# Mixer steps reordered at five waits, and expert weights fetched in 12 KB runs

**Profile.** How to read it: one execution, slowest core, us unless ns; L and a number is a source line. 1 busy time by engine, 2 the same in 40 slices (tenths; PEclk the granted TensorE clock), 3 DMA queues, 4 the chain that set the end, 5 groups by cost and what they waited for, 6 DMA issues and landing times.

```text
span 2133.6 us, 30232 instructions
## 1 busy us (share of the span) xinstructions
PE 1698.9 (80%) x13286; PEld 1328.2 (62%) x13286; DVE 825.1 (39%) x1292; ACT 639.4 (30%) x959; POOL 103.7 (5%) x100
## 2 busy tenths in 40 slices
PE   7988799999987899996998866755657876746464
PEld 7977789999986889995676543423323544313141
DVE  4686456555686356552624330100102532101011
ACT  5673435545674335432211120000001331000001
POOL 6000000005000000000001000000000000000000
PEclk9998999999998899997999988979878998888796
DMA  6342345546433345545222099999999148999996
GB/s 221 134 139 80 125 142 179 183 154 207 143 111 100 109 153 179 183 138 172 98 79 79 2 360 406 401 406 403 404 405 321 57 161 312 403 406 401 406 401 249
DMA packets 212907, 480.76 MB, mean 225 GB/s; under 512 B 6049, under 2 KB 116968, under 8 KB 212713
## 3 DMA queue, kind: packets, MB, share of 16 engines
q1 hardware_dynamic: 211561, 476.27, 60.8%
q0 software_dynamic: 800, 1.44, 0.4%
q10 hardware_dynamic: 416, 1.11, 0.2%
HBM read 477.76 MB, written 1.05 MB: 224 GB/s over the span
## 4 chain that ended last, share of the span: by engine, by line
PE 61%; DMA 19%; DVE 11%; ACT 4%; SPq 2%; issue 2%; ACTq 0%; DVEq 0%
PE psum L509 10%; PE psum L510 9%; PE psum L511 9%; DMA more_ring<-in_exp_w_down 8%; DMA more_ring<-in_exp_w_up 7%; PE psum L1320 5%; PE psum L972 4%; PE psum L1341 3%; DMA ring<-in_exp_w_up 3%; PE psum L1139 3%; PE psum L658 2%; PE psum L987 2%; DVE ring_lo L2033 2%; SPq L142 2%; PE psum L1303 1%
## 5 line engine op out<-in xcount | busy, mean ns | idle before, releaser
L2033 DVE TENSOR_TENSOR ring_lo<-ring,w_hi 128x1024 fp32r<-128x1024 f32 (+1 forms) x236 | 277.0, 1186 | 300.9 <-ACT w_hi L1452 300.5
L1452 ACT ACTIVATE w_hi<-ring 128x1024 fp32r<-128x1024 f32 (+3 forms) x268 | 264.0, 1000 | 315.1 <-PE psum L511 299.7
L509 PE MATMUL psum<-xT_hi,w_hi 128*128 128x256 f32 x736 | 215.9, 293 | 4.4 <-DVE xT_lo L2075 3.1
L1341 PE MATMUL psum<-more_ring,low 128*32 128x512 f32 x576 | 121.2, 796 | 118.1 <-DMA more_ring<-in_exp_w_down 76.8
L1320 PE MATMUL psum<-more_ring,xT 128*32 128x256 f32 x1920 | 158.3, 399 | 70.1 <-DMA more_ring<-in_exp_w_up 39.1
L510 PE MATMUL psum<-xT_lo,w_hi 128*128 128x256 f32 x736 | 211.6, 287 | 0.0
L511 PE MATMUL psum<-xT_hi,ring_lo 128*128 128x256 f32 x736 | 211.3, 287 | 0.0
L1320 PEld LDWEIGHTS psum<-more_ring,xT 128*32 128x32 f32 x1920 | 85.0, 113 | 136.7 <-DMA more_ring<-in_exp_w_up 51.8
L509 PEld LDWEIGHTS psum<-xT_hi,w_hi 128*128 128x128 f32 x736 | 144.9, 197 | 9.8 <-DVE xT_lo L2075 3.9
L509 PE MATMUL psum<-x_hi,w_hi 128*128 128x256 f32 x512 | 143.5, 280 | 3.8 <-DVE x_lo L1994 3.8
L510 PEld LDWEIGHTS psum<-xT_lo,w_hi 128*128 128x128 f32 x736 | 144.9, 197 | 0.1
(11 more groups left out here) (409 smaller groups left out, 3026.7 us busy)
## 6 DMA issues: line engine op xcount, KB each, us to landing
more_ring<-in_exp_w_down SPq DMA_DIRECT2D x48, 1536.0 KB, 21.1
more_ring<-in_exp_w_gate SPq DMA_DIRECT2D x40, 1536.0 KB, 19.2
more_ring<-in_exp_w_up SPq DMA_DIRECT2D x40, 1536.0 KB, 19.1
ring<-in_w_in SPq DMA_DIRECT2D x26, 1536.0 KB, 6.6
ring<-in_exp_w_gate SPq DMA_DIRECT2D x24, 1536.0 KB, 19.1
ring<-in_exp_w_up SPq DMA_DIRECT2D x24, 1536.0 KB, 18.9
ring<-in_w_up SPq DMA_DIRECT2D x20, 1536.0 KB, 7.1
ring<-in_w_down SPq DMA_DIRECT2D x16, 1536.0 KB, 6.8
```

The lines of the kernel that those rows point to most:

```text
L509: pe.matmul(o, w[0], x[0], start=start, stop=False, skip_group_check=shared)
L1341: last = pe.matmul(y[32 * e:32 * e + 32, b, :], k.ehidT[:, e, c, 32 * j:32 * j + 32], k.ring.view(("dn2", i, g, e, r0))[:, r, b * 512:(b + ...
L1452: a.activation(hi, u, ACT.Copy).then_inc(*k.whi.up(n))
L2033: eng.tensor_tensor(lo, u, hi.bitcast(F32), ALU.subtract).then_inc(*k.wlo(n).up(n))
```

**Old kernel.**

| What | Value |
|---|---|
| Median of 3 runs | 2134.41 us (2132.69 to 2135.57) |
| The profiled execution | 2134.79 us, span 2133.6 us |
| Busy share of the span | PE 80%, PEld 62%, DVE 39%, ACT 30%, POOL 5% |
| Chain that ended last | PE 61%, DMA 19%, DVE 11%, ACT 4% |
| First stack, layers 0 and 1 | about 0 to 1070 us; PE busy 485.86 and 486.24 us of 535 each |
| Expert layers | about 1240 to 1620 us and 1760 to 2110 us; 394 to 403 GB/s in most of it |
| DMA | 480.76 MB, mean 225 GB/s |

**Task.**

```python
def hybrid_mixer(h, w_in_l, qn, kn, lb, onorm, w_sb_l, w_dsa_l, w_hg_l, w_out_l):
    ... = jnp.split(h @ w_in_l, _split_points(), axis=-1)
    y_sb = stick_breaking_attention(...).reshape(B, T, W_SB) @ w_sb_l
    ...
    y_dsa = dsa_attention(q, k, dv, q_i, k_i, iw).reshape(B, T, W_DSA) @ w_dsa_l
    o = hgrn2(heads(hq, N_HG), heads(hf, N_HG), heads(hi, N_HG), lb.reshape(N_HG, HG_DK))
    o = rms_norm(o, onorm) * jax.nn.silu(heads(hg, N_HG))
    y_hg = o.reshape(B, T, W_HV) @ w_hg_l
    mixed = jax.nn.sigmoid(g_sb) * y_sb + jax.nn.sigmoid(g_dsa) * y_dsa + jax.nn.sigmoid(g_hg) * y_hg
    return mixed @ w_out_l

def expert_choice_ffn(xn, w_router, w_gate, w_up, w_down):
    cap = EC_CAPACITY_FACTOR * T // N_EXPERTS          # 32 tokens for each of 16 experts
    aff = jax.nn.softmax((xn @ w_router).astype(jnp.float32), axis=-1)
    g, idx = lax.top_k(jnp.swapaxes(aff, 1, 2), cap)
    xg = xn[bidx, idx]
    hid = jax.nn.silu(jnp.einsum('becd,edf->becf', xg, w_gate)) * jnp.einsum('becd,edf->becf', xg, w_up)
    y = jnp.einsum('becf,efd->becd', hid, w_down) * g[..., None].astype(xn.dtype)
    return jnp.zeros_like(xn).at[bidx, idx].add(y)
```

**Patch.** Expert units are now read so that partition p takes four (gate, up) or three (down) rows of the weights that lie one behind the other: one run of 12 KB a partition. The rows of a product are then in another order, so the gather of tokens takes every fourth column of `xn`, the gains come in that order from a new small tensor `xg_gain` loaded once, and the 768 hidden columns are taken with a stride of three (12 bytes) as the moving operand, so that the down product finds them. The number of matmuls, their shapes and the bytes loaded stay. In the mixers of the first stack, TensorE does half of the first branch ahead of two small steps; ScalarE splits some weight pieces earlier; VectorE does some splits, selections and branch sums at other places of its order.

```diff
--- before.py
+++ after.py
@@ -133,13 +133,19 @@
...
 
-    def load(self, sp, key, src, rows, cols):
+    def load(self, sp, key, src, rows, cols, runs=False):
         s = self.order.pop(0)
...
         self.was[s], self.now[key] = key, (s, rows, cols)
-        sp.dma_start(self.view(key), src.rearrange("(c p) n -> p c n", p=P)).then_inc(*self.landed[s].up(key, by=16))
+        if runs:
+            t, at = self.places[s]
+            to, of = t[:, at, 0:rows * cols], src.rearrange("(p c) n -> p (c n)", c=rows)
+        else:
+            to, of = self.view(key), src.rearrange("(c p) n -> p c n", p=P)
+        sp.dma_start(to, of).then_inc(*self.landed[s].up(key, by=16))
 
...
@@ -353,6 +359,8 @@
...
         self.iota = r.take("iota", [P, CAP])
+        self.xg_gain = r.take("xg_gain", [P, DEPTH, ND])
         self.mainT = r.take("mainT", [P, ND, T])
...
@@ -883,10 +891,10 @@
...
     T_("g2")
+    pe.wait_ge(*ps.act("sbv", l, 2).at("sbv", l, 2))
+    pe_branch(k, l, 0, 3, k.oT, 0)
     pe_hg_small(k, l, 1)
     pe_hg_small(k, l, 2)
-    pe.wait_ge(*ps.act("sbv", l, 2).at("sbv", l, 2))
-    pe_branch(k, l, 0, 3, k.oT, 0)
     pe_branch(k, l, 0, 3, k.oT, 1)
...
@@ -1300,7 +1308,9 @@
...
         for tt in range(NT):
-            last = pe.matmul(o[:, d // 4, (d % 4) * P:(d % 4 + 1) * P], k.xn[:, tt, d * P:(d + 1) * P],
+            at = d // 4 * 4 * P + d % 4
+            last = pe.matmul(o[:, d // 4, (d % 4) * P:(d % 4 + 1) * P], k.xn[:, tt, at:at + 4 * P - 3:4],
                              k.pick_t[:, tt, g * P:(g + 1) * P], start=tt == 0, stop=tt == 1)
...
@@ -1318,7 +1328,7 @@
...
                         last = pe.matmul(o[32 * j:32 * j + 32, b, 0:256], k.xgT[:, r0 + r, 32 * e:32 * e + 32],
-                                         u[:, r, j * 256:(j + 1) * 256], start=r0 + r == 0, stop=r0 + r == ND - 1)
+                                         u[:, r, j:E_FF:3], start=r0 + r == 0, stop=r0 + r == ND - 1)
                 last.then_inc(*k.ring.used.up(*unit))
...
@@ -1335,7 +1345,7 @@
...
         for r in range(3):
-            j, c = (r0 + r) // 2, (r0 + r) % 2
+            j, c = r, r0 // 3
             for b in range(2):
...
@@ -1455,8 +1465,7 @@
...
     q = k.first[name, l] + j + PIECES
-    if q < k.first["o0", l]:
-        act_hi(k, q)
+    act_hi(k, q)
 
...
@@ -1464,11 +1473,11 @@
...
 
-def act_panel(k, l, name, dst, scale=1.0):
+def act_panel(k, l, name, dst, scale=1.0, first=0):
 
...
     _, n, rows = PANEL[name]
-    for j in range(panel_pieces(n, rows)):
+    for j in range(first, panel_pieces(n, rows)):
         act_refill(k, l, name, j)
...
@@ -1666,8 +1675,10 @@
...
     act_dsa_index(k, l, 1, 4)
+    act_refill(k, l, "hi", 0)
+    act_refill(k, l, "hi", 1)
     act_sb_scores(k, l, 2)
-    act_panel(k, l, "hi", k.hvg[:, :, 0:256])
+    act_panel(k, l, "hi", k.hvg[:, :, 0:256], first=2)
     act_hs(k, l)
...
@@ -1688,18 +1699,14 @@
...
     act_gate(k, l, 4, 2)
-    act_refill(k, l, "g5", 0)
     act_hg_out(k, l)
-    act_gate(k, l, 5, 1)
+    act_gate(k, l, 5)
     act_dsa_weights(k, l, 0)
...
     act_gate(k, l, 8)
-    q = k.first["o0", l]
-    for j in range(PIECES):
-        act_hi(k, q + j)
     for s in range(4):
...
@@ -1897,7 +1904,7 @@
...
         for d in range(4):
-            m = a.activation(k.xgT[:, d, :], ps.of(*key)[:, 0, d * P:(d + 1) * P], ACT.Copy, scale=gain[:, d:d + 1])
+            m = a.activation(k.xgT[:, d, :], ps.of(*key)[:, 0, d * P:(d + 1) * P], ACT.Copy, scale=k.xg_gain[:, i, d:d + 1])
         m.then_inc(*ps.act(*key).up(*key))
...
@@ -2397,22 +2404,22 @@
...
     dve_dsa_index(k, l, 1, 0)
+    dve_dsa_index(k, l, 1, 4)
     low("hs", 1, 2)
-    dve_dsa_index(k, l, 1, 4)
     dve_hg_scan(k, l)
+    dve_sb_values(k, l, 1)
     low("hs", 3)
-    dve_sb_values(k, l, 1)
     dve_sb_scores(k, l, 2)
-    low("g0", 0, 1)
+    low("g0", 0)
     dve_hg_args(k, l, 128)
     dve_hg_args(k, l, 64)
+    low("g0", 1)
     dve_dsa_select(k, l, (0, 1))
...
     dve_hs(k, l)
-    low("g1", 0)
     dve_hg_level(k, l, 128)
     dve_hg_level(k, l, 64)
-    low("g1", 1, 2)
+    low("g1", 0, 1, 2)
     dve_dsa_select(k, l, (2, 3))
...
@@ -2421,45 +2428,45 @@
...
     dve_dsa_select(k, l, (4,))
-    low("g3", 0)
     dve_hg_level(k, l, 32)
     dve_hg_level(k, l, 16)
+    low("g3", 0)
     dve_dsa_select(k, l, (5,))
-    low("g3", 1, 2)
+    low("g3", 1)
     dve_hg_big(k, l, 32)
...
     dve_hg_args(k, l, 4)
-    low("g4", 0)
-    dve_dsa_select(k, l, (6, 7))
+    low("g3", 2)
+    dve_dsa_select(k, l, (6,))
     dve_hg_level(k, l, 8)
     dve_hg_level(k, l, 4)
+    dve_dsa_select(k, l, (7,))
+    low("g4", 0)
+    dve_dsa_bias(k, l)
     low("g4", 1)
-    dve_dsa_bias(k, l)
+    dve_branch(k, l, 0, 0)
     dve_hg_small(k, l, 1)
...
     dve_hg_args(k, l, 1)
+    dve_branch(k, l, 0, 1)
     low("g4", 2)
-    dve_branch(k, l, 0, 0)
-    dve_branch(k, l, 0, 1)
     dve_hg_level(k, l, 2)
...
     dve_hg_small(k, l, 5)
+    dve_hg_sum(k, l)
     dve_dsa_logits(k, l, 0)
...
     dve_dsa_logits(k, l, 1)
-    low("g6", 1)
-    dve_hg_sum(k, l)
-    low("g6", 2)
-    low("g7", 0)
+    low("g6", 1, 2)
     dve_dsa_weights(k, l, 0)
...
     dve_hg_out(k, l)
-    low("g7", 1, 2)
+    low("g7", 0, 1, 2)
     low("g8", 0)
...
@@ -2803,7 +2810,7 @@
...
         for d in range(4, ND):
-            m = v.tensor_scalar(k.xgT[:, d, :], ps.of(*key)[:, 1, (d % 4) * P:(d % 4 + 1) * P], gain[:, d:d + 1], None, ALU.mult)
+            m = v.tensor_scalar(k.xgT[:, d, :], ps.of(*key)[:, 1, (d % 4) * P:(d % 4 + 1) * P], k.xg_gain[:, i, d:d + 1], None, ALU.mult)
         m.then_inc(*ps.dve(*key).up(*key))
...
@@ -2976,6 +2983,9 @@
...
         g.dma_start(k.router[:, i], ins["router_w_2"][i].rearrange("(c p) e -> p c e", p=P)).then_inc(*k.in_c2.up(by=16))
+    for i in range(DEPTH):
+        g.dma_start(k.xg_gain[:, i, :].rearrange("p (b c) -> p b c", c=4), ins["ffn_norm_g_2"][i].rearrange("(b p c) -> p b c", p=P, c=4)).then_inc(
+            *k.in_c2.up(by=16))
     g.dma_start(k.iota[:, :], c["iota"]).then_inc(*k.in_c2.up("in", by=16))
...
@@ -3046,7 +3056,7 @@
...
     for unit in expert_units(k, i)[early:]:
-        ring.load(sp, *unit)
+        ring.load(sp, *unit, runs=True)
     ring.order = [s for s in ring.order if s < SLOTS]
...
@@ -3059,7 +3069,7 @@
...
     for unit in expert_units(k, i)[:SLOTS + MORE - CLEAR]:
-        ring.load(k.nc.sync, *unit)
+        ring.load(k.nc.sync, *unit, runs=True)
     ring.order = main
...
```

**Estimate beforehand.** The prediction took the expert layers to be bound by the weights' DMA, with TensorE having room. It summed 2134 - 38 (experts) - 5 (mixers) to 2091 us, with a range of 2074 to 2113 us.

**Effect.** Change in run time: -4.1%.

The changed kernel takes 2046.74 us (median of 4 runs, 2045.58 to 2047.88) against 2133.8 us for the kernel before in the same session: a ratio of 0.9591, 95% interval 0.9575 to 0.9608. That is 87 us faster, about twice the 43 us of the forecast, and outside its range.

The account below looks back on a forecast made before the run.

Parts of the forecast that it names:

- the one for the mixers: Mixers of the first stack: about 2.5 us of TensorE's short waits go in each of two layers, 5 us in all.
- the one for the experts: Expert layers: weights in 12 KB runs load at 429 GB/s; 44 us by extrapolation, taken as 38 us.
- The DMA term: Expert layers: gate and up loads fall from 502 to 469 us, down from 246 to 235; 38 us taken.
- the way to the other side: Gate and up products: stride doubles their time, TensorE needs about 155 us against DMA's 150; about 2165 us, slower 0.05.

**Why the prediction was wrong.**

The forecast was 2091 us and the kernel takes 2046.7. The direction was right; of its two terms, the one for the mixers was far too small and the one for the experts too large.

**Main cause: the order of the mixers' steps, 58 us.** The prediction said that the new order removes no work, and that of TensorE's waits for VectorE perhaps 2.5 us a layer would go, 5 us in all. With this order alone, and the experts as before, the kernel took 2076.6 us, 58 us less than before. That no work goes is true (VectorE is busy 570 us of the first stack either way). The step that failed is the size put on it. The prediction took the two largest waits, 7.3 and 5.4 us in a layer, and a fifth of them as gain. TensorE's idle time in the first stack, 978.9 us long, was 87.3 us in all, and the change took 39.6 us of it. Five waits for VectorE make up 35.4 of it, 48.8 us before and 13.4 after: for the level tiles of the third branch, `gate` (14.6 to 0.8), for the sum of its products, `att` (10.7 to nothing), for low parts of weights (8.3 to 0.8), and two of which little went (10.4 to 8.4 and 4.8 to 3.4). So nearly three quarters of five waits went, not a fifth of two.

**The waits were long because VectorE's queue was full and its steps stood in another order than TensorE needed them.** In the kernel before, from 140 to 160 us, VectorE is busy 20.00 of 20 us while TensorE is busy 16.49. With the new order VectorE is as full there (19.90 us), but TensorE is busy 17.88. In such a stretch a step of VectorE that TensorE does not need yet delays one that it needs. The changed kernel with 31 us of memsets that nothing reads, put into VectorE's queue at 161 us and at the same place of the second layer, shows it: TensorE's idle time in the first stack grew by 30.9 us. VectorE's order alone gave 40 of the 58 us (2095.2 us), with ScalarE's earlier splits it was 2088.8, and with TensorE's own step, half a branch product ahead of products that wait, 2076.6. The last two steps share some 18 us, and how they share it stays rough, since the ranges of the first two runs overlap.

**The prediction left the clock out of the sum.** The trace of before had it: in the 20 us from 160, with TensorE busy 13.30, the granted clock was 0.82; from 220 it was 0.78 although TensorE was busy 19.30, behind 20 us in which it was busy 14.52. At a clock under 1 part of the stretch runs at 1.2 GHz and the rest at 2.4. With the gaps shorter, the same 7502 matmuls of the first stack took 869.1 us instead of 891.6, 22.5 us less, at a mean clock of 0.99 instead of 0.96. By the Trainium skill, "TensorE: Matmul & The Clock Gate", section "HAM oscillation — how this bites in real kernels", an array that waits for its inputs again and again starts cold each time; the traces agree, since in the same 20 us from 160 the clock is 1.00 once TensorE is busy 19.60 of them. How much clock a given idle time costs did not come out as one figure: with 39.6 us of idle time gone in many pieces the matmuls took 22.5 us less, and with 31 us added in two blocks they took 4.5 more. What sets that ratio stays open.

**The DMA term: the rate was right, the strides' price was left at nothing; 38 us forecast and 26 measured.** The prediction said that runs of 12 KB would stay whole and give 429 GB/s. They stay whole (24576 more packets of 8 KB and over) and give 425. At 425 instead of 403, 302.0 MB take 711 instead of 749 us, 39 us less. The experts' part alone brought 26 us (2108.8 us). The step that failed is that TensorE has room because the stride of 12 bytes adds no columns; slower products stood only as the way to the other side. The strides did slow TensorE: a gate or up product took 510 ns where it took 379, and a weight load of the gather, with a stride of 16 bytes, 329 ns where it took 192. Between units that the DMA brings every 3.7 us there is room for this, but at the start of each expert layer the ring is full and waits for TensorE, and there it is paid. The first load behind the second router, in the kernel before, after, and with the same 12 KB runs but side-by-side columns (start, us, two issues in a row):

```profile
1780.78 2.10 SPq L142 DMA_DIRECT2D more_ring<-in_exp_w_gate  x2
```

```profile
1708.99 3.20 SPq L148 DMA_DIRECT2D more_ring<-in_exp_w_gate  x2
```

```profile
1700.36 2.06 SPq L148 DMA_DIRECT2D more_ring<-in_exp_w_gate  x2
```

It comes 21.6 us behind the last router product before, 25.7 after, and 21.6 again without the strides; at the first router it is 25.9, 30.1 and 26.2 us from the first router product. These are 8 us for both layers. With side-by-side columns the whole kernel took 2040.3 us, 6.4 us less in the medians, and 11.0 us less in the traces from the first router product to the end: 884.0 us before, 859.1 after, 848.1 without the strides. The medians also hold differences ahead of the first router, which the strides do not touch. By the traces the runs of 12 KB alone would bring 35.9 us, close to the 38, and the strides cost 11 of them.

The other 3 of the 39 us can lie in the first 12 units of a layer, which are loaded while the routing runs: there a faster DMA only waits sooner. No run separates this. The queue at the start of an expert layer (the last two figures are the DMA's busy share and GB/s), in the kernel before:

```profile
1770.00:1780.00 10.00, 7.75 (x58) 7.26 (x61) 2.06 (x6) 3.42 (x6) 0.00 (x0) 0.75 0.04 14
1780.00:1790.00 10.00, 10.00 (x144) 6.98 (x140) 1.01 (x3) 0.78 (x3) 0.00 (x0) 1.00 0.83 303
```

In the kernel after:

```profile
1210.00:1220.00 10.00, 8.73 (x61) 5.40 (x63) 1.13 (x4) 2.43 (x5) 0.00 (x0) 0.83 0.63 242
...
1690.00:1700.00 10.00, 5.48 (x25) 5.37 (x26) 4.20 (x9) 1.02 (x1) 0.00 (x0) 0.53 0.29 125
1700.00:1710.00 10.00, 8.73 (x55) 6.20 (x57) 1.12 (x4) 2.42 (x5) 0.00 (x0) 0.83 0.04 7
```

With 12 KB runs and without the strides:

```profile
1680.00:1690.00 10.00, 0.99 (x4) 0.39 (x4) 8.28 (x24) 0.01 (x1) 0.00 (x0) 0.50 0.86 363
1690.00:1700.00 10.00, 8.28 (x64) 7.67 (x67) 1.52 (x5) 3.45 (x6) 0.00 (x0) 0.77 0.01 2
1700.00:1710.00 10.00, 10.00 (x144) 7.03 (x141) 1.26 (x3) 0.76 (x2) 0.00 (x0) 1.00 0.86 342
```

In the second expert layer the queues stood for about 11 us before, 17 after and 13 without the strides. In the first they stood for some 4 us after (a share of 0.63 in 10 us), and hardly at all without the strides (0.98).

**The way to the other side** was that the strided products take twice their time and TensorE becomes the bound. They take 1.35 times as long, and gate and up units pass through at 178 matmuls in 20 us, 2.7 us a unit of 24, still under the DMA's 3.7 us. So the slowing is real, and its size was not enough to turn the sign.

**What to carry to other kernels.**

When an order of steps changes, don't take the price from a share of the longest waits. Add up all waits of the bounding engine that the order can reach (48.8 us on VectorE here, of 87.3 us idle), and look whether the queue that it waits for is full. Then allow for what the clock gives back. In a full queue, a step that moves behind the one that TensorE needs next can be worth its whole length: 31 us put in there cost 30.9. For a stage bound by loads, the rates at two run lengths gave a usable forecast for a third (429 forecast, 425 measured). The other side of such a change of layout is how the engine then reads: a stride that adds no columns can still cost, and it is paid where the loads wait for the engine.

**What the runs showed of the hardware.**

- Loads into SBUF from memory ran at 401 GB/s in runs of 3 KB, 410 at 4 KB and 425 at 12 KB, with the same 1536 KB in a transfer; one run was one packet. The Trainium skill, "DMA: Bandwidth & Descriptors", section "Why small descriptors are slow (HBM only)", has a fixed cost for each packet, and the rates here agree in kind. An estimate from its figure of about 3 cycles a packet, beside 96 beats of 32 bytes for 3 KB, makes 2.3% from 3 to 12 KB; measured are 6%, and the measurement decides.
- A moving fp32 operand with a step of 12 bytes made a matmul of 256 columns take 510 ns instead of 379, and a stationary one with a step of 16 bytes made a load of 128 columns take 329 ns instead of 192, at the same DMA rate. The Trainium skill, "Advanced Engine Details and Errata", section "Memory Cachelines", has lines of 16 bytes in SBUF and a penalty where each access goes to a different line. The trace agrees at the step of 16 bytes (329 against 192 ns), and it also shows a price at a step of 12 bytes, where one line in three is hit twice.
- With VectorE held for 15.55 us in each layer, TensorE was idle 78.6 us in the first stack, and its 7502 matmuls took 4.5 us more than in the kernel after. In the kernel before it was idle 87.3 us, with waits for the gate tiles of 6.5 us at most where the held kernel has 14.7, and the same matmuls took 22.5 us more. That the length of the gaps makes the difference is not shown.
